# Layer 0's first modulation and the first three chunks go by quarters of the model dimension instead of halves

### What is the reference?

```python
c_act = jax.nn.silu(c)
for i in range(DEPTH):
    mod = c_act @ ada_w[i] + ada_b[i]          # (1024) @ (1024, 6144), float32
    sh1, sc1, g1, sh2, sc2, g2 = jnp.split(mod[:, None, :], 6, axis=-1)
    h = rms_norm(x, norm_mix[i]) * (1.0 + sc1) + sh1
    if i % 2 == 0:
        y = dilated_attention(h, attn_w_qkv[0], ...)   # begins with h @ w_qkv, (256,1024) @ (1024,9216)
    else:
        y = hgrn2_mixer(h, ...)
    x = x + g1 * y
    h = rms_norm(x, norm_ffn[i]) * (1.0 + sc2) + sh2
    x = x + g2 * swiglu(h, ffn_w1[i], ffn_w3[i], ffn_w2[i])
```

### Which lines change?

The columns of `ada_w` for layer 0's shift and scale now come in four quarters, each of 8 loads of 256 KB for 256 channels, and each quarter is followed by the matching halves of three units: quarters 0 and 1 by the halves of units 0, 1 and 2, quarters 2 and 3 by those of units 3, 4 and 5. x stands ahead of all of `ada_w` in the queue and comes as two loads, one for each tile of tokens. TensorE forms the modulation of all 32 loads, now in four strips of 128 columns, and VectorE's `first_sum` is gone. The products of a quarter are 12 matmuls of 512 columns for each chunk, with the modulation matmuls of the next quarter between them. ScalarE and VectorE round and split half units. The affine, the rounding and the rest of h go by quarters, two channel blocks of 128 at a time for each tile; the direct write of `hT_hi` in the second half and ScalarE's `second_half_tile` are gone. VectorE scales x by the reciprocal norm, and takes the transposes of tile 1 out of PSUM, both of which ScalarE did before.

Blank context lines are left out; removed runs are cut after their first line. Left out too are the list of semaphores, the waits of GpSimd (which now ask for all 32 modulation steps ahead of the next block's loads) and the conditions that keep the later loops from rounding and splitting units 4 and 5 again.

```diff
--- before.py
+++ after.py
@@ -146,6 +146,10 @@
         first_w = [part(at, [ADA_COLS]) for at in (2048, 5120, 6144, 7168, 8192, 11264, 12288, 13312)]
+        def first_part(q, k):
+
+            return first_w[k][:, 512 * (q % 2):512 * (q % 2) + 512]
+
         qT = part(0, [2, NG, 2 * SEQ])
         kT = part(3072, [2, NG, 2 * SEQ])
         vN = part(6144, [2, T, NG * 2 * P])
@@ -191,7 +195,7 @@
         def first_shift(kc):
-            c = (48 if kc >= 4 else 56) + kc % 4
+            c = 48 + 4 * (kc // 2) + kc % 2
             return small[:, c:c + 1]
         def hidT(v, n):
@@ -293,11 +298,11 @@
         def _(sp):
             def first_load(n):
-                blk, k = divmod(n, KC)
...
+                q, k = divmod(n, KC)
+                if q >= 2:
+                    sp.wait_ge(s["first_mm"], KC * (q - 2) + k + 1)
+                sp.dma_start(first_part(q, k).rearrange("p (w c) -> p w c", w=2),
+                             fourths(a["ada_w"][0, k * P:(k + 1) * P, :], q)).then_inc(first_in[n % 16], 16)
             def load_unit(m):
@@ -307,40 +312,31 @@
                     slot = raw[:, m % RAW, :].rearrange("p (k n) -> p k n", k=nk)
                     sp.dma_start(slot[:, :, c0:c0 + n], src).then_inc(raw_in[m % RAW], 16)
-            def load_by_halves(m):
...
+            def load_half(m, k):
+
+                for src, nk, c0, n in pieces(m):
+                    slot = raw[:, m, :].rearrange("p (k n) -> p k n", k=nk)
+                    sp.dma_start(slot[:, k:k + 2, c0:c0 + n], src[:, k:k + 2, :]
+                                 ).then_inc(raw_in[m] if k else first_half_in[m], 16)
             sp.dma_start(rows[0:KC, :], a["c"].rearrange("a (k d) -> (a k) d", d=P)).then_inc(s["c_in"], 16)
-            for n in range(2):
...
+            sp.dma_start(x[:, 0], a["x"][0, 0:P, :]).then_inc(s["x_in"], 16)
+            sp.dma_start(x[:, 1], a["x"][0, P:2 * P, :]).then_inc(s["x_in1"], 16)
+            for q in range(4):
+                for k in range(KC):
+                    first_load(KC * q + k)
+                for n in range(3):
+                    load_half(3 * (q // 2) + n, 2 * (q % 2))
+            sp.wait_ge(s["tab_cp"], 1)
+            sp.dma_start(scratch, tabT).then_inc(s["tab_out"], 16)
+            for m in range(6, UNITS):
                 if m == M_FFN0 + 8:
                     sp.wait_ge(s["att_nm"], 2 * HEADS)
                     sp.dma_start(levels, a["pair_masks"][:, P:]).then_inc(s["masks_in"], 16)
                 load_unit(m)
-                if m == RAW - 1:
-                    sp.wait_ge(s["tab_cp"], 1)
-                    sp.dma_start(scratch, tabT).then_inc(s["tab_out"], 16)
                 if m in (RAW + 2, RAW + 3):
                     sp.wait_ge(s["tab_out"], 16)
-                    sp.wait_ge(s["first_mm"], 2 * KC - SUMMED)
+                    sp.wait_ge(s["first_mm"], 4 * KC)
                     load_bias(sp, m - RAW - 2)
                 if m == 20:
                     sp.dma_start(diagonal[:], a["pair_masks"][:, 0:P]).then_inc(s["masks_in"], 16)
@@ -591,26 +587,28 @@
                                               start=True, stop=True)
                 mm.then_inc(s["ada_red"], 1)
-            def quarters(dst, left, right, start, stop):
-
+            def strip_bank(q):
+
+                return bank[(3, 7, 6, 7)[q]]
+
+            def first_chunk(n):
+
+                q, k = divmod(n, KC)
+                pe.wait_ge(first_in[n % 16], 16 * (n // 16 + 1))
+                if n == KC:
+                    pe.wait_ge(s["h0_raw"], 4)
+                if n == 3 * KC:
+                    pe.wait_ge(s["mod_sum"], 2)
                 for r in range(4):
-                    mm = nc.tensor.matmul(dst[32 * r:32 * r + 32, 0:256], left, right[:, r * 256:(r + 1) * 256],
...
+                    mm = nc.tensor.matmul(strip_bank(q)[32 * r:32 * r + 32, 0:P], cact32[:, k, :],
+                                          first_part(q, k)[:, r * P:(r + 1) * P], start=k == 0, stop=k == KC - 1)
                 mm.then_inc(s["first_mm"], 1)
-            def first_columns(half, dst):
...
+            def first_columns(q):
+
+                pe.wait_ge(s["mod_copy"], q + 1)
+                nc.tensor.transpose(strip_bank(q)[:, P:2 * P], acc[:, 1, q * P:(q + 1) * P], ident[:]
+                                    ).then_inc(s["mod_red"], 1)
             def keep_clock(n, b=0):
@@ -621,83 +619,73 @@
             pe.wait_ge(s["pool_setup"], 5)
             nc.tensor.transpose(bank[0][:, 0:KC], rows[0:KC, :], ident[0:KC, 0:KC]).then_inc(s["c_t"], 1)
             pe.wait_ge(s["cact_w"], 1)
-            first_chunk(0, start=True)
-            first_chunk(1)
             keep_clock(3)
+            for k in range(4):
+                first_chunk(k)
+                keep_clock(1)
+            norm_t(0, 0)
+            first_chunk(4)
+            first_chunk(5)
             pe.wait_ge(s["rows_in"], 16 * (len(ROWS) + 1))
             nc.tensor.transpose(bank[1][:, 0:NROWS], rows[0:NROWS, :], ident[0:NROWS, 0:NROWS]).then_inc(s["cols_t"], 1)
-            first_chunk(2)
...
             norm_t(0, 1)
             first_chunk(6)
+            first_chunk(7)
             pe.wait_ge(s["rel_in"], 16 * 5)
             nc.tensor.matmul(bank[2][0:GH, 0:TABLE], rel3, tabw, start=True, stop=True).then_inc(s["tab_mm"], 1)
-            first_chunk(7, stop=True)
-            first_columns(0, bank[3])
+            first_columns(0)
             keep_clock(2)
-            def half_unit(m):
-
-                half, n = divmod(m, 3)
+            def part_unit(q, n, middle=(), late=None):
+
+                m = 3 * (q // 2) + n
+                ks = (2 * (q % 2), 2 * (q % 2) + 1)
                 b = chunk_bank(n)
+                hi, lo = ("xn_hi", "xn_lo") if q % 2 else ("first_hi", "first_lo")
                 w = [v.rearrange("p (k n) -> p k n", k=4) for v in (hi_of(m), wlo[:, m % RAW, :])]
-                def product(lhs, w, t, start, stop, ks=range(4)):
+                def product(lhs, w, t, start, stop):
                     for k in ks:
-                        mm = nc.tensor.matmul(bank[b + t][:], lhs[:, 4 * half + k, t * P:(t + 1) * P], w[:, k, :],
-                                              start=start and half == 0 and k == 0, stop=stop and half == 1 and k == 3)
+                        mm = nc.tensor.matmul(bank[b + t][:], lhs[:, 4 * (q // 2) + k, t * P:(t + 1) * P], w[:, k, :],
+                                              start=start and q == 0 and k == 0, stop=stop and q == 3 and k == 3)
                     return mm
-                if m in (0, 3):
...
+                pe.wait_ge(s["rounded" if q % 2 else "half_rounded"], m + 1)
+                pe.wait_ge(s[hi], 2 * (q // 2) + 1)
+                product(hT_hi, w[0], 0, True, False)
+                pe.wait_ge(s[lo], 2 * (q // 2) + 1)
+                product(hT_lo, w[0], 0, False, False)
+                for k in middle:
+                    first_chunk(KC * (q + 1) + k)
+                pe.wait_ge(s[hi], 2 * (q // 2) + 2)
+                product(hT_hi, w[0], 1, True, False)
+                pe.wait_ge(s[lo], 2 * (q // 2) + 2)
                 product(hT_lo, w[0], 1, False, False)
-                if m == 2:
-                    first_columns(1, bank[7])
-                pe.wait_ge(s["split"], m + 1)
+                if late is not None:
+                    first_columns(late)
+                pe.wait_ge(s["split" if q % 2 else "half_split"], m + 1)
                 product(hT_hi, w[1], 0, False, True)
-                product(hT_hi, w[1], 1, False, True).then_inc(s["pe_unit"], 1)
...
+                mm = product(hT_hi, w[1], 1, False, True)
+                if q % 2:
+                    mm.then_inc(s["pe_unit"], 1)
+
+            for q in range(4):
+                more = q < 3
+                part_unit(q, 0)
+                if q == 0:
+                    pe.wait_ge(s["tab_cp"], 1)
+                    pe.wait_ge(s["mod_sum"], 1)
+                    pe.wait_ge(s["h0_raw"], 4)
+                if more:
+                    first_chunk(KC * (q + 1))
+                part_unit(q, 1, middle=(1, 2) if more else ())
+                if more:
+                    for k in (3, 4, 5):
+                        first_chunk(KC * (q + 1) + k)
+                part_unit(q, 2, middle=(6, 7) if more else (), late=q + 1 if more else None)
             def qkv_unit(m):
                 if m < 6:
-                    half_unit(m)
                     return
                 pr, j = divmod(m, QU)
                 n = 5 * pr + min(j // 2, 4)
@@ -1071,7 +1059,7 @@
                     rsqrt(small[:, 2 + t:3 + t], small[:, 8 + t:9 + t], "xn_ln", "xn_rstd", 2 * q + t, 1.0 / D,
                           small[:, 10 + t:11 + t])
                     return
-                act.wait_ge(s["x_in"], 16)
+                act.wait_ge(s["x_in1" if t else "x_in"], 16)
                 act.wait_ge(s["pool_setup"], 5)
                 if t:
```

(158 more changed lines are left out.)

104 lines of the change are left out of this document (1 added, 103 removed).

### What does the profiler show before the change?

One profiled execution on the slowest core, in us unless ns is written; L12 is line 12 of the kernel. 1 busy time (PEld: TensorE's weight loads), 2 busy tenths in 40 slices (PEclk: granted clock), 3 DMA queues, 4 the chain that ended last, 5 costly groups with the idle time before them and its releaser, 6 DMA issues. The chain is left out here.

```text
span 834.2 us, 12202 instructions
## 1 busy us (share of the span) xinstructions
PE 818.4 (98%) x4864; PEld 670.3 (80%) x4864; DVE 604.3 (72%) x771; ACT 437.1 (52%) x565; POOL 64.6 (8%) x122
## 2 busy tenths in 40 slices
PE   7899999999999999999999999999999999999998
PEld 3578889888888887887787888878888888887886
DVE  1787797788788786787666876899979666545544
ACT  5366454455446565443334365897686544334421
POOL 3010111111111000111111100000010000000000
PEclk9999999999999999999999999999999999999999
DMA  9998878878877644888888855544455476766521
GB/s 323 367 357 262 289 238 266 259 265 251 274 248 243 206 151 166 288 295 303 292 272 289 286 177 186 161 130 145 153 157 195 157 237 225 245 199 192 165 98 51
DMA packets 122140, 189.06 MB, mean 227 GB/s; under 512 B 5715, under 2 KB 91080, under 8 KB 122084
## 3 DMA queue, kind: packets, MB, share of 16 engines
q1 hardware_dynamic: 109828, 146.10, 53.7%
q0 software_dynamic: 12256, 42.18, 14.7%
HBM read 187.18 MB, written 1.09 MB: 226 GB/s over the span
## 5 line engine op out<-in xcount | busy, mean ns | idle before, releaser
L1455 DVE TENSOR_TENSOR wlo<-raw,whi 128x2048 fp32r<-128x2048 f32 x119 | 271.7, 2287 | 37.8 <-ACT whi L1028 37.7
L1028 ACT ACTIVATE whi<-raw 128x2048 fp32r<-128x2048 f32 (+1 forms) x125 | 235.7, 1888 | 23.9 <-DMA raw<-in_attn_w_qkv_dram 14.6
L497 PE MATMUL bank<-whi,hT_hi 128*128 128x512 f32 (+1 forms) x728 | 195.2, 392 | 0.9 <-ACT hT_hi L1028 0.8
L497 PE MATMUL bank<-wlo,hT_hi 128*128 128x512 f32 (+1 forms) x752 | 193.4, 381 | 0.0
L497 PE MATMUL bank<-whi,hT_lo 128*128 128x512 f32 (+1 forms) x728 | 187.1, 381 | 0.0
L497 PEld LDWEIGHTS bank<-wlo,hT_hi 128*128 128x128 f32 x752 | 137.4, 188 | 27.8
L497 PEld LDWEIGHTS bank<-whi,hT_hi 128*128 128x128 f32 x728 | 129.3, 188 | 30.3 <-issue 7.6
L497 PEld LDWEIGHTS bank<-whi,hT_lo 128*128 128x128 f32 x728 | 132.7, 188 | 26.1
L1476 DVE SCALAR_TENSOR_TENSOR acc<-ada_w,cact,acc 128x1024 f32<-128x1024 f32 x80 | 102.4, 1279 | 12.8 <-DMA ada_w<-in_ada_w_dram 11.7
L1295 ACT ACTIVATE arena<-bank 128x256 f32<-128x256 f32 x44 | 14.5, 381 | 159.4 <-PE bank L497 159.4
L1813 DVE TENSOR_TENSOR arena<-bank,arena 128x256 f32<-128x256 f32 x44 | 16.6, 420 | 92.8 <-ACT arena L1295 92.8
(11 more groups left out here) (192 smaller groups left out, 751.7 us busy)
## 6 DMA issues: line engine op xcount, KB each, us to landing
raw<-in_ffn_w_dram SPq DMA_DIRECT2D x88, 512.0 KB, 4.9
ada_w<-in_ada_w_dram POOLq DMA_DIRECT2D x80, 512.0 KB, 5.2
raw<-in_attn_w_qkv_dram SPq DMA_DIRECT2D x60, 512.0 KB, 5.7
raw<-in_ffn_w_dram SPq DMA_DIRECT2D x22, 1024.0 KB, 5.0
raw<-in_hgrn_w_in_dram SPq DMA_DIRECT2D x16, 1024.0 KB, 5.4
arena<-in_ada_w_dram SPq DMA_DIRECT2D x16, 512.0 KB, 10.3
raw<-in_attn_w_qkv_dram SPq DMA_DIRECT2D x4, 1024.0 KB, 5.7
raw<-in_attn_w_out_dram SPq DMA_DIRECT2D x4, 1024.0 KB, 6.8
```

Source lines behind the costliest of these rows:

```text
L497: mm = nc.tensor.matmul(dst[t][c][:, 0:n], lhs[:, k0 + k, t * P:(t + 1) * P], w[:, k, c * 512:c * 512 + n], start=start and k == 0, stop=s ...
L1028: return nc.scalar.activation(dst, src, ACT.Copy)
L1455: nc.vector.tensor_tensor(wlo[:, m % RAW, :], raw[:, m % RAW, :], fp(hi_of(m)), ALU.subtract).then_inc(s["split"], 1)
```

### How fast was the old version?

| | |
|---|---|
| time, median of 3 | 837.93 us (835.84 to 839.07) |
| the profiled execution's own time | 836.05 us |
| its span in the trace | 834.2 us |
| TensorE matmul busy | 818.4 us (98%) |
| TensorE weight load busy | 670.3 us (80%) |
| VectorE busy | 604.3 us (72%) |
| ScalarE busy | 437.1 us (52%) |
| DMA of all queues, mean | 227 GB/s |
| granted TensorE clock | 0.999 |

### Did it help?

New time over old: 1.0101, so slower.

The changed kernel takes 845.58 us (median of 4, 845.18 to 846.56) against 837.02 us for the kernel before, a ratio of 1.0101 (95% interval 1.0085 to 1.0117): it is 1% slower. The span of its profiled execution is 843.6 us against 834.2 us.

The account below looks back on a forecast made before the run. The kernel was taken as DMA-bound up to 23 us, then TensorE-bound. First product 8.2 us earlier, interval to unit 5's end 44.5 us instead of 39.4: about 3 us saved, so 834.5 us, range 829.5 to 839.0.

Parts of the forecast that it names:

- The time moves by as much as the end of unit 5: TensorE runs nearly without a gap from unit 5's end (62.43 us); that end moves to 59.3 us, saving about 3 us.
- The first product starts at 14.8 us: Start of TensorE's products: after loads, rounding, affine and the rest of the chain, 8.2 us earlier than 22.99 us.
- Half of unit 0 was put down as landed at 12.5 us: Opening loads: x, one quarter and half of unit 0, 3.7 MB at 292 then 364 GB/s, landed at about 12.5 us.
- From the first product to the end of unit 5 it is 46 us less overlap, so 44.5 us: TensorE's qkv interval, 39.4 us before: 32.8 us of products plus modulation steps and hand-overs, some 46 us minus overlap.
- The 1.5 us for overlap: Same interval: the reduction from some 46 us to 44.5 us, put down as overlap.
- 24 steps at 0.3 us: Modulation steps of 128 columns behind the first product: about 7.5 us, plus 2.5 us for falling in and out.
- three hand-overs of 2.2 us with 0.9 us covered: Column hand-overs from transpose to next unit, three instead of one: with the transposes about 3.5 us.
- The strongest way to the other side: Hand-overs also wait for DMA, steps cost as at 256 columns: interval 49 us, time 840 us; slower was given 0.10.

### Why was the prediction wrong?

The main cause. In quarters instead of halves, the kernel starts its first product 4.3 us earlier, but the first of the three open output chunks of the qkv projection is complete 8.3 us later (59.9 us against 51.5). Each chunk is only complete in the last of four passes instead of the last of two, so 120 of the 144 products stand ahead of that point instead of 96, 5.5 us by the 0.23 us of one; and the modulation steps and hand-overs between the products add 7.2 us. The next unit of weights, unit 6, needs PSUM banks that come free when ScalarE and VectorE have normalised the first two chunks. That takes 11.1 us from the completion of the first chunk (12.1 us before), and TensorE can fill less of it, as the chunks now end 2.7 us apart instead of 5.4. So unit 6 starts 7.4 us later, at 71.0 us instead of 63.6, after 4.6 us without work, and then runs 1.6 us longer at a lower granted clock. Together that is 9.0 us in the trace and 8.6 us in the medians. Leaving out 21 of the 24 modulation steps behind the first product (which makes shift and scale wrong) took the time from 845.6 to 840.8 us, and giving unit 6 the banks of the first chunk on top of it took it on to 835.1 us, 0.25% under the kernel before.

Point by point:

- **The time moves by as much as the end of unit 5, the last unit of those three chunks.** This step failed, and it is the largest term that was missing, 6.1 us. The end of unit 5 moved from 62.4 to 65.4 us, the rest of the kernel by 9.0 us. The forecast looked at TensorE alone. In the trace of the kernel before, the second chunk was normalised at 63.55 us and unit 6 began at 63.60 us, so the start of unit 6 already hung on the chain of squares, sums and normalisation, which takes 5.9 us a chunk. That chain starts when the first chunk is complete. With unit 6 in the other banks the gap closed and the low clock went; with the output projection's tile order changed as well the kernel took 841.1 us, 4.5 us less.
- **The low clock behind the stall** was not foreseen. After TensorE stood for 4.6 us, the granted clock averaged 0.77 over unit 6, between the levels 1.2 and 2.4 GHz, and the unit took 7.16 us instead of 5.58 us. Where the gap was taken away the clock stayed at 1.00. The Trainium skill has a rule for this, in "TensorE: Matmul & The Clock Gate", section "What's actually happening": "the default state is throttled, and activity releases the throttle". All three profiles with that gap agree: unit 6 began slowly (four products in 2.07 or 2.08 us against 1.20 us) and got faster while it ran.
- **The first product starts at 14.8 us.** It started at 18.7 us, 3.9 us later. Half of unit 0 was put down as landed at 12.5 us, by bytes over the rates of the kernel before; it landed at 14.9 us. The queues moved 279 GB/s up to 12 us and 345 from there to 23 us, against 292 and 364 before, and the loads behind it share the engines: at these rates about 4.3 MB had been moved by 14.9 us, and not the 3.7 MB of the sum. By the same sum the 5.8 MB of the kernel before are in at 18.2 us, and its ScalarE got half of unit 0 at 19.7 us. But the landing was not what held the first product: ScalarE had that half rounded by 15.9 us and waited 2.2 us more for h. The larger part was TensorE's own order. Four matmuls on the identity stand between its first modulation steps and kept the transposes of x until 12.9 us, though x of tile 0 was scaled at 8.2 us. Without them the first product came at 16.3 us, 2.4 us earlier. The other 1.5 us of the miss are not split: in that run the landing and the chain of transposes, modulation and affine ended within 0.2 us of each other.
- **From the first product to the end of unit 5 it is 46 us less overlap, so 44.5 us.** The sum of the terms was right: it measured 46.65 us. The 1.5 us for overlap had no row behind it and did not come. The terms by themselves: 7 steps cost 2.6 us, so 24 are about 8.9 us by estimate, where 10 us had been put; the rest of the overhead is about 5 us where 3.5 us had been put, and 2.2 us of it are TensorE's waits for the rounded h at the start of the three later quarters. Two of the terms were also added up loosely: 24 steps at 0.3 us are 7.2 us and not 7.5, and three hand-overs of 2.2 us with 0.9 us covered are 3.9 us and not 3.5. That changes the sum by 0.1 us.
- **The strongest way to the other side** was named as hand-overs that wait for loads and modulation steps as dear as at 256 columns, 840 us. The direction was right and the reason wrong: TensorE waited for no load behind its first product, and a step did not cost as much as before (0.37 us with all that hangs on it, against 0.54 us). The rate of the loads did fall: the stretch from the first product to the end of unit 5 moved 362 GB/s before and 346 GB/s after. Rows of `ada_w` are now 1 KB long, and 19,403 of 19,942 packets of the first 62 us are under 2 KB, before 11,780 of 16,419; no run changes the row length alone. The Trainium skill, "DMA: Bandwidth & Descriptors", section "Why small descriptors are slow (HBM only)", names a fixed cost per packet; the 4% here agree in direction. It cost TensorE no wait. With 21 steps left out, at the same 349 GB/s, TensorE waited 0.21 us for one load.

What stays open: the changed kernel is 9.0 us behind at the output projection and 9.4 us at the end of the span, and the 0.4 us between are not explained. Also, three of the seven profiles have a dip of the granted clock (to 0.83 to 0.93 over 10 us) somewhere from 510 to 540 us, and the others have none, without any edit in that part of the kernel; by the run that has the deepest one it blurs single times by an estimated 1 us. Whether another order of ScalarE's and VectorE's work, the normalisation ahead of the rounding and splitting of unit 6, would have closed the gap was not tried.

### What carries over to other kernels?

Cutting the contraction into more passes lets the first product start earlier, but every output is complete only in the last pass: ask when the first output is done and what rate its consumers can take them at, not only when the first product starts and the last ends. A wait that ends exactly when an engine arrives (63.55 and 63.60 us here) isn't in the list of waits, but it is the next bound; look for it before forecasting that a shift of one engine carries through. An overlap is only subtracted from a sum if a row shows which two things overlap.

### What did the runs show of the hardware?

- After 4.6 us without work TensorE came back at a lower granted clock in all three profiles with that gap, and stayed there for a varying time: unit 6 took 7.16, 7.71 and 8.13 us, against 5.58 us in the kernel before.
- A matmul on the identity put in to hold the clock isn't free when it stands ahead of something: four of them kept the transposes of x back by 2.9 us, and without them the granted clock up to 18 us was still 1.00 (three others ahead of them and two behind stayed).
- Falling from products in fp32r to a short group of modulation matmuls and back costs little more than the matmuls: in a quarter, 7 of 8 steps with three of four interruptions cost 2.6 us. Two steps back to back take 0.65 us, so the 7 alone are some 2.3 us by estimate.
